# Moving the third merge branch into the paged attention, with a shorter ring of values

## The diff under test

The third branch leaves `merge_and_project` and runs inside `attend_sample`, one tile per 7.5 chunks. Its 24 products per tile are cut in four pieces of six, placed between `turn(g, 3)` and `weigh(g-4)` of four iterations; its transposes (`turn_y`) stand in the iteration before a tile's first piece. The gated result goes to `merged`, which now stays in SBUF across both stages. The gates are loaded into the place of the result. The loads of `y_c`, of the gates and of the weight are issued by ACT. One PSUM bank `acc` serves transposes and products; it takes the place of `x_ps`, whose contents move into free columns of `o_ps` (with new waits on `kept` and `new_taken`). `v_late` is gone: the values' ring has 3 chunks, and the values of chunk `g-4` are loaded behind the keys of chunk `g`. `probs` has one buffer instead of two. In the merge, 34 units are left; POOL adds both branches, and each `mg` slot is reloaded after its add.

```diff
-def attend_sample(nc, arena, shared, z, cache_k, cache_v, logf, decay_past, y_a, o_gla, branch_a):
+def attend_sample(nc, arena, shared, z, cache_k, cache_v, logf, decay_past, y_a, o_gla, y_c, merged, branches):
...
-    RING, V_RING = arena.RING, 2 * arena.RING
+    RING, LAG = arena.RING, 4
...
+    PRODUCTS = [(k, a, b) for k in range(CH) for a, b in ((0, 0), (0, 1), (1, 0))]
+    FIRST_UNIT = 4
+    BEGINS = [FIRST_UNIT + t * 15 // 2 for t in range(TILES)]
+    PIECE_AT = {BEGINS[t] + d: (t, p) for t in range(TILES) for p, d in enumerate((0, 1, 3, 4))}
+    GATE_AT = {BEGINS[t] + d: (t, h) for t in range(TILES) for h, d in enumerate((2, 5))}
+    TURN_AT = {begin - (1 if t else 2): t for t, begin in enumerate(BEGINS)}
...
-        v_late = m.sb("v_late", [P, V_RING - RING, CP, D_A])
...
-        probs = m.sb("probs", [P, 2, CK])
+        probs = m.sb("probs", [P, CK])
...
-        x_ps = m.ps("x_ps", [P, BLK])
+        acc = m.ps("acc", [P, BLK])
...
+        x_new, x_turned = o_ps[:, 1, P:P + SAMPLE], o_ps[0:SAMPLE, 0, 2 * P:3 * P]
...
-            for g in range(RING, V_RING):
-                load_both(g, g, first=True)
-            with sp.Fori(1, G // V_RING) as i:
-                for slot in range(V_RING):
-                    load_both(i * V_RING + slot, slot)
...
+            with sp.Fori(3, G // RING) as i:
+                for slot in range(RING):
+                    load_k(i * RING + slot, slot, find(i * RING + slot))
+                    load_v(i * RING + (slot - LAG), (slot - LAG) % RING, find(i * RING + (slot - LAG)))
...
         @block.gpsimd
...
+            pool.memset(merged[SAMPLE:P, MID], 0.0).then_inc(zeroed, 1)
...
         @block.scalar
...
+            def load_c(t):
+                wait_from(act, y_turned, t)
+                n = rows_of(t)
+                act.dma_start(in_c[0:n], y_c[tokens(t, n), :]).then_inc(c_loaded, 16)
+
+            def load_mg(t):
+                wait_from(act, gated, 2 * (t - 1))
+                n, first = rows_of(t), Z_MG + 2 * NH
+                src = z[first:first + NH, tokens(t, n), :].rearrange("b p n -> p b n")
+                act.dma_start(merged[0:n, place_of(t)].rearrange("p (h n) -> p h n", n=BLK), src).then_inc(mg_loaded[t % 2], 16)
...
+            def high_y(t):
+                act.wait_ge(y_turned, t + 1)
+                wait_from(act, acc_done, 2 * t)
+                act.copy(h_parts[:, 0].rearrange("p k c -> p (k c)"), acc[:]).then_inc(hi_ready, 1)
+
+            def branch(g):
+                if g < FIRST_UNIT:
+                    split(g)
+                if g in BEGINS and g < BEGINS[LAST]:
+                    load_c(BEGINS.index(g) + 1)
+                    load_mg(BEGINS.index(g) + 1)
+                if g in TURN_AT:
+                    high_y(TURN_AT[g])
+
             for g in range(4):
                 load_d(g)
+            load_c(0)
+            for k in range(CH):
+                act.dma_start(w_raw[:, k, 1], branches[2][0, k * P:(k + 1) * P, :]).then_inc(w_loaded[k], 16)
+            load_mg(0)
...
         @block.vector
...
+            def gate(t, h):
+                n, at = rows_of(t), slice(h * BLK, (h + 1) * BLK)
+                dst = merged[0:n, place_of(t), at]
+                dve.wait_ge(mg_loaded[t % 2], 16 * (t // 2 + 1))
+                dve.wait_ge(acc_done, 2 * t + h + 1)
+                dve.tensor_tensor(dst, acc[0:n], dst, ALU.mult).then_inc(gated, 1)
+
+            def branch(g):
+                if g < FIRST_UNIT:
+                    low_split(g)
+                if g in TURN_AT:
+                    low_y(TURN_AT[g])
...
         @block.tensor
...
+                wait_from(pe, kept, n * PER - 2)
...
+                    if (w + 2) % CHUNKS == 0 and w + 2 < G:
+                        pe.wait_ge(new_taken, (w + 2) // CHUNKS + 1)
...
+            def turn_y(t):
+                pe.wait_ge(c_loaded, 16 * (t + 1))
+                wait_from(pe, gated, 2 * t)
+                for k in range(CH):
+                    mm = pe.transpose(acc[:, k * P:(k + 1) * P], in_c[:, k * P:(k + 1) * P], ident[:])
+                mm.then_inc(y_turned, 1)
+
+            def piece(t, p):
+                h = p // 2
+                if p == 0:
+                    pe.wait_ge(lo_ready, t + 1)
+                if p == 2:
+                    pe.wait_ge(gated, 2 * t + 1)
+                for x in range(p % 2 * len(PRODUCTS) // 2, (p % 2 + 1) * len(PRODUCTS) // 2):
...
+                    mm = pe.matmul(acc[:], h_parts[:, a, k], w[:, k, b, h * BLK:(h + 1) * BLK], start=begin, stop=end)
...
+                if g in PIECE_AT:
+                    piece(*PIECE_AT[g])
+                if g in TURN_AT:
+                    turn_y(TURN_AT[g])
                 if is_chunk(g - 4):
                     weigh(g - 4, 0)
                     weigh(g - 4, 1)
...
-def merge_and_project(nc, arena, z, y_a, o_gla, y_c, x_all, branches, w_out, g_final, y_prompt, y_sample):
+def merge_and_project(nc, arena, merged, z, y_a, o_gla, x_all, branches, w_out, g_final, y_prompt, y_sample):
...
-    NB = 3
+    NB = 2
...
             def load_mg(t, i):
-                if i == 0:
-                    wait_from(sp, gated, NB * (t - 1) + 1)
-                else:
-                    wait_from(sp, added, 2 * (t - 1) + i)
+                wait_from(sp, added, 2 * (t - 1) + i + 1)
...
-            load_c(0)
             load_mg(0, 0)
-            for s in range(2 * CH, 3 * CH):
-                load_w(s)
```

More of the change, by code:

```diff
@@ L2356, in v_of @@
         def v_of(w):
[L2357 to L2358 removed]
+            return shared.v_early[:, w % RING]
         @block.sync
@@ L2453, in _ @@
             pool.tensor_copy(lift_r[:], lift[:]).then_inc(made, 1)
-            for n in range(1, DEC_BATCH):
+            place(1)
+            for n in range(2, DEC_BATCH):
                 place(n)
@@ L2529, in take_new @@
                 wait_from(dve, new_exp, n)
-                dve.tensor_tensor(scores_new[:], x_ps[:, 0:SAMPLE], mask[:, n], ALU.add).then_inc(new_taken, 1)
+                dve.tensor_tensor(scores_new[:], x_new, mask[:, n], ALU.add).then_inc(new_taken, 1)
                 dve.wait_ge(new_taken, n + 1)
@@ L2619, in _ @@
                     copy_keys(g, 3)
+                if c == 1 and n < DEC_BATCH:
+                    take_new(n)
                 if even and is_seg(s):
@@ L2770, in merge_and_project @@
         gain = m.sb("gain", [P, D_MODEL])
+        m.sb("below", [P, arena.BELOW - (2 * KC * P + 4 * D_MODEL)])
+        m.sb("merged_room", [P, TILES * D_MODEL])
+        mg = m.sb("mg", [P, 2, D_MODEL])
+        eps = m.sb("eps", [P, 1])
+        both = m.sb("both", [P, SAMPLE])
+        sumsq, log_ms, rstd = (m.sb(x, [P, 2, B_HEADS]) for x in ("sumsq", "log_ms", "rstd"))
+        sumsq2, log_ms2, rstd2 = (m.sb(x, [P, 2]) for x in ("sumsq2", "log_ms2", "rstd2"))
+        square = m.sb("square", [P, B_HEADS, B_VAL])
+        with ExitStack() as first:
+            w = first.enter_context(nc.sbuf_tensor("mo_w", [P, NB, CH, 2, D_MODEL], F32R))
+        with ExitStack() as first:
+            w_raw = first.enter_context(nc.sbuf_tensor("mo_w_raw", [P, NB, CH, 2, D_MODEL], F32))
+        wo = m.sb("wo", [P, KC, 2, D_MODEL], F32R)
         mt = [mt0, mt1]
-        acc = m.ps("acc", [P, NB, NH, BLK])
+        acc = m.ps("acc", [P, 3, NH, BLK])
         t_ps = m.ps("t_ps", [P, 2, CH, P])
@@ L2981, in _ @@
             high(1)
-            for s in range(CH + 2, 3 * CH):
+            for s in range(CH + 2, 2 * CH):
                 split(s)
@@ L2986, in _ @@
                     high(u + 1)
-                if i == 1 and t < LAST:
+                if i == 0 and t < LAST:
                     stats(t + 1)
```

164 lines of the change are left out of this document (90 added, 74 removed).

## The program it belongs to

```
ya = fox_attention(q, k_all, v_all, ...) * silu(ga)
merged = (gates[:, :, 0] * einsum('bte,ed->btd', ya, w_branch_a)
          + gates[:, :, 1] * einsum('bte,ed->btd', yb, w_branch_b)
          + gates[:, :, 2] * einsum('bte,ed->btd', yc, w_branch_c))
out = x + einsum('btd,de->bte', merged, w_out)
y = rms_norm(out, g_final)
```

## Baseline

| | |
|---|---|
| median of 3 runs | 3414.36 us (3410.0 to 3414.4) |
| the profiled execution, its own time | 3416.05 us |
| its span, first to last instruction | 3414.3 us |
| mean granted TensorE clock | 0.983 of full speed |
| PE, PEld, DVE, ACT, POOL busy | 93%, 72%, 52%, 41%, 31% |
| sample attention | 2162.8 to 2890.0 us |
| merge units | 2890.0 to 3202 us |
| output projection | 3204.8 to the end |
| DMA moved | 817.78 MB, mean 240 GB/s |

### Its profile

The page is one execution under the profiler, slowest core; times in us unless marked ns, Lnnn a source line. Parts: engine busy times, 40 slices in busy tenths (PEclk is TensorE's granted clock), DMA queues, the critical chain, the costliest instruction groups (busy, mean ns, idle before and its releaser), DMA issues. The chain is left out here.

```text
span 3414.3 us, 58799 instructions
## 1 busy us (share of the span) xinstructions
PE 3175.8 (93%) x20175; PEld 2455.5 (72%) x20175; DVE 1775.6 (52%) x3118; ACT 1414.2 (41%) x2928; POOL 1044.3 (31%) x991
## 2 busy tenths in 40 slices
PE   7899999999999999999799999888888887999998
PEld 6678887787788778888577777555555555778787
DVE  4425556787756565555566666244444444444432
ACT  4412223454622474654577777422332333211222
POOL 2511313244354535140378788300000000222100
PEclk9999999999999999999799999999999999999999
DMA  7878788788879787878412222699999999554322
GB/s 270 306 229 270 237 253 263 243 317 277 291 249 322 237 292 243 278 239 230 121 38 63 66 66 90 235 386 386 382 388 383 386 385 333 192 167 166 130 88 83
DMA packets 430462, 817.78 MB, mean 240 GB/s; under 512 B 98605, under 2 KB 120021, under 8 KB 430186
## 3 DMA queue, kind: packets, MB, share of 16 engines
q1 hardware_dynamic: 418130, 807.02, 70.1%
q10 hardware_dynamic: 11488, 5.11, 0.6%
q0 software_dynamic: 576, 2.10, 0.2%
HBM read 674.11 MB, written 132.67 MB: 236 GB/s over the span
## 5 line engine op out<-in xcount | busy, mean ns | idle before, releaser
L1495 PE MATMUL prj_z_ps<-prj_w_hi,prj_h_ring 128*128 128x512 f32 x1792 | 724.2, 404 | 12.4 <-DMA prj_h_ring<-hops_scratch 7.3
L1497 PE MATMUL prj_z_ps<-prj_w_hi,prj_h_ring 128*128 128x512 f32 x1792 | 703.6, 393 | 0.0
L1496 PE MATMUL prj_z_ps<-prj_w_lo,prj_h_ring 128*128 128x512 f32 x1792 | 701.7, 392 | 0.0
L1964 POOL TENSOR_TENSOR pa_p_lo<-pa_probs,pa_p_hi 128x512 fp32r<-128x512 f32 (+1 forms) x320 | 368.2, 1170 | 108.0 <-ACT pa_p_hi L1976 104.7
L1495 PEld LDWEIGHTS prj_z_ps<-prj_w_hi,prj_h_ring 128*128 128x128 f32 x1792 | 339.1, 189 | 82.7 <-issue 8.2
L1497 PEld LDWEIGHTS prj_z_ps<-prj_w_hi,prj_h_ring 128*128 128x128 f32 x1792 | 338.2, 189 | 74.9
L1496 PEld LDWEIGHTS prj_z_ps<-prj_w_lo,prj_h_ring 128*128 128x128 f32 x1792 | 339.2, 189 | 66.5
L2645 PE MATMUL sa_t_ps<-arena_ident,arena_k_raw 128*128 128x128 f32 x2048 | 278.7, 279 | 114.9 <-DMA arena_k_raw<-in_cache_k_dram 104.3
L2525 DVE COPY sa_kT<-sa_t_ps 128x512 f32<-128x512 f32 x256 | 177.1, 692 | 355.6 <-PE sa_t_ps L2645 348.0
L2645 PEld LDWEIGHTS sa_t_ps<-arena_ident,arena_k_raw 128*128 128x128 f32 x2048 | 223.5, 141 | 167.2 <-DMA arena_k_raw<-in_cache_k_dram 136.3
L2469 ACT COPY sa_kT<-sa_t_ps 128x512 f32<-128x512 f32 x256 | 150.1, 586 | 444.2 <-PE sa_t_ps L2645 421.2
(11 more groups left out here) (414 smaller groups left out, 6209.0 us busy)
## 6 DMA issues: line engine op xcount, KB each, us to landing
prj_h_ring<-hops_scratch SPq DMA_DIRECT2D x448, 512.0 KB, 4.5
arena_k_raw<-in_cache_k_dram SPq DMA_DIRECT2D x512, 256.0 KB, 5.7
shared_v_early<-in_cache_v_dram SPq DMA_DIRECT2D x260, 256.0 KB, 5.9
sa_v_late<-in_cache_v_dram SPq DMA_DIRECT2D x252, 256.0 KB, 6.0
z_scratch<-prj_z_sb SPq DMA_DIRECT2D x224, 256.0 KB, 5.6
prj_raw<-in_w_main_dram SPq DMA_DIRECT2D x104, 256.0 KB, 5.9
arena_mg<-z_scratch SPq DMA_DIRECT2D x48, 512.0 KB, 4.8
hops_scratch<-prj_h_ring SPq DMA_DIRECT2D x32, 512.0 KB, 5.8
```

The lines of the kernel that those rows point to most:

```text
L1495: pe.matmul(out, h[:, 0, k], hi, start=(k == 0), stop=False)
L1496: pe.matmul(out, h[:, 0, k], lo, start=False, stop=False)
L1497: mm = pe.matmul(out, h[:, 1, k], hi, start=False, stop=(k == HK - 1))
L1964: pool.tensor_tensor(p_lo[:, s % P_RING, 0:w], probs[:, s % P_RING, 0:w], p_hi[:, s % P_RING, 0:w].bitcast(F32), ALU.subtract).then_inc(pl ...
```

## A guess before measuring

Attention was taken as bound by DMA bandwidth, the merge by PE. Merge -104.8, bytes +39.2, head +3 and tail -5 gave -67.6 us: 3347 from 3414.4, range 3325 to 3380 for 8 in 10.

## Timing with the edit

Faster: a run takes 1.3% less time than it did.

| | before | after |
|---|---|---|
| median of 4 runs each, same chip | 3414.4 us (3410.0 to 3414.8) | 3366.2 us (3365.6 to 3371.1) |
| ratio | | 0.9865, 95% interval 0.9848 to 0.9882 |
| profiled execution, span | 3414.3 us | 3363.8 us |

A forecast was written before the change was run, and what follows sets the result against it.

The forecast's parts named there:

- The merge: Merge stage, bound by PE: 17 units go, mostly at 6.02 us each, and no new wait appears; -104.8 us.
- rival 4: Merge waits for its gates, their round of 8.4 us growing past 12; 17 us more, 3364; chance 5%.
- PE's work under DMA: Sample attention: PE's added 0.80 us per chunk makes 5.44, which fits under 5.90 of DMA at no cost.
- The bytes: Sample attention: 15.1 MB of added loads at 385 GB/s cost their full time, 39.2 us.
- rival 3: Added bytes are free, through two queues adding up or the head's unused time; 39 us fall away, 3308; chance 7%.
- So I cost the smaller ring at nothing in the steady part: Sample attention: the shorter values' ring keeps 4 to 5 MB open or under way, so it costs 0 us.
- the pace: Steady attention: added bytes spread over 128 chunks add 0.31 us each, from 5.59 to 5.90 us a chunk.
- rival 2: Sample attention: SP's cycle, forecast at 5.27 us, becomes the bound and the kernel slower; 3484 with 7 us; chance 6%.
- half of its sign: Steady attention: rival 2 would show as DMA share under 1 with SP's issues standing wall to wall.
- The head and the tail: Attention's start: iteration 5 7 us later, +3 us net; its end: 12 us from last load to merge, not 17, -5.
- The projection: Final stage, after the merge: untouched by the change, 0 us.

The follow-up runs named there:

- Experiment 3: Changed kernel with one product in each piece instead of six (68 instead of 408), all loads as they are: 3363.4 us, ratio 0.9848.
- the ring alone: Kernel before with only SP's new load order and three value slots: 3438.3 us; with page numbers read once a chunk (one reading), 3429.5 us.
- experiments 1 and 4: 1: kernel before with new load order and three value slots, 3438.3 us. 4: page numbers read once, in that kernel 3429.5, in the changed kernel 3368.0 us.
- experiment 9: Changed kernel with ACT's third-branch loads issued behind `qT` and `kn`: 3362.4 us; also with page numbers read once and gates loaded three tiles at a time: 3351.3 us.

## Review

### Why the forecast was right in kind and 19 us too good

**The merge.** Right: -104.0 for -104.8. Units of 6.02 us, no new wait for gates (rival 4 falls).

**PE's work under DMA.** Right. Experiment 3 prices all but 68 of the products at 3 us, no more than noise.

**The bytes.** Right, once they are measured where nothing else moves. From the ring alone to the changed kernel, both with one reading, the steady part goes from 704.1 to 735.1 us: +31.0, give or take the few us between two profiles. Of the 15.1 MB some 2.9 (the weight, the first tile) are loaded in the head, so 12.2 MB fall here; 12.2/385 GB/s is 31.7. They come through ACT's queue and cost in full, as far as this can tell, so rival 3 falls; the rule of the Trainium skill that queues add no bandwidth (Trainium Kernel Development and Optimization, § Key Constraints), cited above, holds here with two queues at work.

**The step that failed: "So I cost the smaller ring at nothing in the steady part".** My reasons were of depth: are enough bytes open? They are: landing went up, and three slots in `v_late` lose nothing. (The depth itself I had too high: 4 to 5 MB, where 379 GB/s times 6.9 us is 2.6 MB. SP's own cycle opens the loads later than the slots would allow.) But the sum took 385 GB/s as the engines' constant, and that was a mean over two halves, values to `v_early` and values to `v_late`. The steady part adds up from the runs:

| step | steady part, us | change | of it without the last four weighings |
|---|---|---|---|
| before | 689.4 | | 681.9 |
| new order, one reading, six slots | 687.1 | -2.3 | 676.6 |
| three slots, all in `v_early` | 704.1 | +17.0 | 692.8 |
| third branch's work and bytes | 735.1 | +31.0 | 723.0 |
| second reading of page numbers | 733.6 | -1.5 | 720.5 |

The -2.3 and -1.5 are no more than two profiles of one program differ by. So it is the term of the ring, 0 in my sum, that measures +14.7. Without it, the steady part would have risen by 29.5 us, for the 31.7 of its bytes.

**Luck in the pace.** Up to the last four weighings the rise is 38.6 us, and the forecast had 39.2 (0.31 us a chunk, measured 0.31). The mechanism does not deserve this. I spread all 15.1 MB over the chunks, although 2.9 of them (7.5 us) were loaded in the head, and I left out the ring, which costs 10.9 us here (681.9 to 692.8) and 3.8 in the last four weighings. The two errors nearly cancel in the pace and don't in the whole stage, where the head's bytes come on top.

**SP (rival 2).** I gave its cycle 5.27 us, with gaps of 0.70. By the rows after it is 2.08 + 0.69 + 1.95 + 0.73 = 5.45 at its shortest, and often one issue is 0.7 us longer. Rival 2 didn't come, though half of its sign did: the issues stand wall to wall, at a share of 1.05. It stood nearer than the 0.6 us of my numbers: 0.4 by the shortest cycle, some 0.15 by the pace of the ring alone (5.71 against 5.86). It sets the pace in the ring alone (experiments 1 and 4), and it is the likely reason why taking the bytes away gave back 11 us and not 32.

**The head and the tail.** Iteration 5 starts 41.2 us after the stage's start, 31.4 before: +9.8 for my 7. From ACT's issues come 3.8 (experiment 9) where I had 2.8. The stalls behind the splitting of the weight are there, 0.86 for ACT and 0.83 for DVE:

```profile
2188.58 0.66 PE L2741 MATMUL sa_t_ps<-arena_ident,arena_k_raw 128*128 128x128 f32 x4 [0.86 <-ACT sa_kT L2506]
2190.07 2.56 PE L2741 MATMUL sa_t_ps<-arena_ident,arena_k_raw 128*128 128x128 f32 x12 [0.83 <-DVE sa_kT L2596]
```

After the last value landed (2929.6) the merge started 10.3 us later, for my 12. But the last values no longer come at the engines' pace: the DMA share is 0.84 from 2915 to 2929 in the windows above, and SP waits 6.2 us for the weighing from 2900 to 2932, three times. Head and tail together cost 11.1 us outside the steady part, for 5.5 in my sum (its 37.2 less the 31.7 of bytes). The whole +55.3 of the stage is 9.7 up to the first weighing, 38.6 at the pace, 5.6 in the last four weighings and 1.4 from there to the merge.

**The projection.** "Untouched" in the program, 3.6 us longer in time. 1.4 of it is the clock in its first 24 products: they take 8.44 us instead of 7.08, at a mean granted clock of 0.64 instead of 0.78, after PE had waited 2.7 us in both kernels. So more of them ran at the lower of the clock's two levels (the longest take 795 ns, the median 395); why more of them, these rows don't show. The rest is the place of a buffer, see below.

**What stays open.** Why the loads run faster with the values in `v_late`. The buffers differ in place alone: `k_raw` begins at byte 18048 of each partition, `v_early` at 54912, `v_late` at 80640. `k_raw` and `v_early` are nine times 4096 bytes apart, and `v_late` is not a multiple of that away; whether this matters, or what else is written and read nearby, was not tried. Nor was the changed kernel with its value slots at `v_late`'s place. From 378 to 392 GB/s the same bytes take 3.6% less time, 26 us of 734; as SP's cycle and PE's work (92% busy) stand close below, I would expect less.

### What to carry to other kernels

A DMA share at its ceiling doesn't mean a fixed rate: the same loads moved 378 to 392 GB/s at the same share, by the buffer that they went to. Before a ring is cut, split its rate by destination, and ask not only how many slots stay but which. And when work is moved into a DMA-bound stage, look for the stage's own idle stretch first: here its first 40 us took 6 MB more for 0.4 us, once they didn't stand ahead of all keys.

### What the hardware showed that I had not expected

- The place of a buffer: 378, 383, 387 and 392 GB/s with none, a quarter, half and all of the values in `v_late`, whose ends are 29 us apart in the kernel's time.
- Issues stretch when a queue is far ahead: with one reading of page numbers four issues take 2.3 to 2.6 us instead of 1.95 to 2.08, and landing stays near 8.2 us, which at 380 GB/s is some 12 loads of 256 KB in flight. This is no fixed depth: with three slots in `v_late` the issues are as long, and keys land in 6.0 us, some 9 loads:

```profile
2514.90 2.52 SPq L2371 DMA_DIRECT2D arena_k_raw<-in_cache_k_dram  x4
2517.52 2.23 SPq L2371 DMA_DIRECT2D sa_v_late<-in_cache_v_dram  x4
```

- The place of a buffer shows on PE too. The projection's tiles take turns in two buffers of turned input, `mt0` (`arena_mt`, at byte 38528 in both kernels) and `mt1` (`mo_mt`, moved from 192608 to 54912; the weight moved too, from 127072 to 160992). Durations min/median/max in ns, before, from `mt1` and from `mt0`:

```profile
L3168 PE MATMUL mo_acc<-mo_wo,mo_mt x384: 387/389/478, 3218.4 to 3394.1; 128*128 128x512 f32 x192
L3168 PE MATMUL mo_acc<-mo_wo,arena_mt x384: 391/395/795, 3204.8 to 3405.3; 128*128 128x512 f32 x192
```

And after:

```profile
L3270 PE MATMUL mo_acc<-mo_wo,mo_mt x384: 391/394/480, 3165.6 to 3343.7; 128*128 128x512 f32 x192
L3270 PE MATMUL mo_acc<-mo_wo,arena_mt x384: 389/394/795, 3150.7 to 3354.9; 128*128 128x512 f32 x192
```

Before, a tile's 48 products take 11.00 us from `mt1` (5.45 and 5.55 on both sides of the next tile's transposes) and 11.28 from `mt0`; after, they take 11.28 from both. That is 0.28 us for each of the 8 tiles in `mt1`, 2.3 of the 3.6 us. In all seven kernels with the new layout besides the changed one `mt1`'s median is 394, in the five others with the old layout 389. Moving the weight changed nothing for `mt0`, so I put it down to `mt1`'s own place; no run moves one of the two alone. `mt0` and the new `mt1` lie, like `v_early`, a whole number of 4096 bytes from `k_raw`'s start, the old `mt1` and `v_late` don't; this was not tried either.
